# An 11-slot weight ring: neighbouring experts stored interleaved and loaded by one transfer of 4 MB, quarters stored in arrays of their own

**Profile.** The page is one execution under the profiler, slowest core; times in us unless marked ns, Lnnn a source line. Parts: engine busy times, 40 slices in busy tenths (PEclk is TensorE's granted clock), DMA queues, the critical chain, the costliest instruction groups (busy, mean ns, idle before and its releaser), DMA issues.

```text
span 1157.6 us, 11865 instructions
## 1 busy us (share of the span) xinstructions
PE 909.7 (79%) x5070; PEld 402.1 (35%) x5070; DVE 271.8 (23%) x706; ACT 181.5 (16%) x418; POOL 22.8 (2%) x34
## 2 busy tenths in 40 slices
PE   8999976676767676688999998686766676766996
PEld 6865331222122222132488553131312122211333
DVE  4744311001010101010734361010101010101056
ACT  2233210101010101010324241010101001100121
POOL 0001000000000000000200100000000000000011
PEclk9999998889798989789999999888888878887998
DMA  9984899999999999999994189999999999999951
GB/s 353 406 352 162 357 428 427 429 428 427 427 427 428 427 427 428 427 421 401 386 416 188 61 311 427 429 427 427 429 427 427 430 427 427 429 427 424 415 225 37
DMA packets 52076, 439.32 MB, mean 380 GB/s; under 512 B 3890, under 2 KB 5554, under 8 KB 29490
## 3 DMA queue, kind: packets, MB, share of 16 engines
q1 hardware_dynamic: 50514, 436.86, 90.8%
q10 hardware_dynamic: 1120, 1.57, 0.4%
q0 software_dynamic: 384, 0.05, 0.0%
HBM read 437.42 MB, written 1.05 MB: 379 GB/s over the span
## 4 chain that ended last, share of the span: by engine, by line
DMA 51%; PE 44%; DVE 3%; SPq 1%; issue 1%; ACT 0%; DVEq 0%
DMA ring<-in_w_down 18%; DMA ring<-in_w_gate 16%; DMA ring<-in_w_up 15%; PE bank L1282 13%; PE bank L1062 7%; PE bank L1070 6%; PE bank L1320 6%; PE bank L1181 5%; PE bank L1268 3%; PE bank L1155 1%; SPq L364 1%; PE bank L1172 1%; DMA ring<-in_w_in_a 1%; DVE acc L936 1%; PE bank L1218 1%
## 5 line engine op out<-in xcount | busy, mean ns | idle before, releaser
L1282 PE MATMUL bank<-ring,scratch 128*32 128x512 f32 x2048 | 305.3, 666 | 106.9 <-DMA ring<-in_w_up 67.1
L1320 PE MATMUL bank<-ring,scratch 128*32 128x512 f32 x1024 | 172.7, 715 | 80.5 <-DMA ring<-in_w_down 69.7
L1282 PEld LDWEIGHTS bank<-ring,scratch 128*32 128x32 f32 x2048 | 70.5, 119 | 299.2 <-issue 153.5
L1320 PEld LDWEIGHTS bank<-ring,scratch 128*32 128x32 f32 x1024 | 37.9, 127 | 203.2 <-DMA ring<-in_w_down 101.7
L936 DVE TENSOR_TENSOR acc<-acc,bank 128x512 f32<-128x512 f32 x60 | 39.5, 677 | 283.5 <-PE bank L1352 283.5
L1268 PE MATMUL bank<-scratch,h 128*128 128x128 f32 x512 | 71.6, 289 | 26.4 <-DVE acc L936 19.1
L1268 PEld LDWEIGHTS bank<-scratch,h 128*128 128x128 f32 x512 | 62.9, 197 | 61.1 <-issue 57.6
L1062 PE MATMUL bank<-hT,ring 128*128 128x256 f32 (+2 forms) x464 | 83.2, 336 | 0.9 <-DMA ring<-in_w_in_a 0.9
L553 ACT ACTIVATE scratch<-bank,cols_ln 128x128 f32<-128x128 f32 x128 | 51.7, 454 | 200.7 <-PE bank L1268 199.3
L1062 PEld LDWEIGHTS bank<-hT,ring 128*128 128x128 f32 (+1 forms) x464 | 72.6, 189 | 9.6 <-ACT hT L463 1.5
L1070 PE MATMUL bank<-ring,hT 128*128 128x512 f32 (+1 forms) x208 | 70.5, 495 | 0.4 <-ACT hT L472 0.4
(11 more groups left out here) (155 smaller groups left out, 538.8 us busy)
## 6 DMA issues: line engine op xcount, KB each, us to landing
ring<-in_w_gate SPq DMA_DIRECT2D x64, 2048.0 KB, 31.8
ring<-in_w_up SPq DMA_DIRECT2D x64, 2048.0 KB, 35.3
ring<-in_w_down SPq DMA_DIRECT2D x64, 2048.0 KB, 35.9
ring<-in_w_ple_gate SPq DMA_DIRECT2D x4, 2048.0 KB, 24.0
ring<-in_w_in_a SPq DMA_DIRECT2D x3, 2048.0 KB, 17.3
ring<-in_w_o_a SPq DMA_DIRECT2D x2, 2048.0 KB, 21.2
ring<-in_w_q_b SPq DMA_DIRECT2D x2, 2048.0 KB, 20.0
ring<-in_w_o_b SPq DMA_DIRECT2D x2, 2048.0 KB, 20.9
```

Source lines behind the costliest of these rows:

```text
L1282: ins = mm(o[lane, :], xgT[:, k, lane], expert_row(S, first_slot, kind, quarters, e, k), start=(k == 0), stop=(k == GATE_ROWS - 1))
L1320: return mm(bank[4 + half_][lane, :], midT[:, k, lane], expert_row(S, c, DOWN, in_quarters(DOWN, place), e, k)[:, half_ * 512:(half_ + 1) ...
```

**Old kernel.**

- median of 3 runs: 1158.76 us (1158.33 to 1160.61)
- the profiled execution: 1159.76 us, span 1157.6 us
- TensorE busy (matmuls): 909.7 us, 79%
- VectorE, ScalarE busy: 271.8 us, 181.5 us
- moved by DMA: 439.32 MB in 52076 packets, mean 380 GB/s
- chain that ended last: DMA 51%, TensorE 44%, VectorE 3%

**Computes.**

```python
def hier_moe(h, w_rg, b_rg, w_re, b_re, w_gate, w_up, w_down):
    ...                                   # top group, then top 2 experts of it, for each token
    def expert_block(args):
        xb, e = args
        return (jax.nn.silu(xb @ w_gate[e]) * (xb @ w_up[e])) @ w_down[e]
    ...                                   # weighted sum of each token's experts

def reference(x, p, ...):                 # DEPTH = 2
    for i in range(DEPTH):
        mix = dsa_attention(...) if i < N_A_LAYERS else moba_attention(...)
        h = layer_norm(ALPHA * h + mix, ln_g[i, 0], ln_b[i, 0])
        ffn = hier_moe(h, ..., w_gate[i], w_up[i], w_down[i])
        h = layer_norm(ALPHA * h + ffn, ln_g[i, 1], ln_b[i, 1])
        ple = (p[i] @ w_ple[i]) * jax.nn.sigmoid(h @ w_ple_gate[i])
        h = layer_norm(ALPHA * h + ple, ln_g[i, 2], ln_b[i, 2])
    return h
```

**Patch.** The host stores the matrices of experts 2i and 2i+1 interleaved by partition row, so that both together are one block with 32 KB for each partition. SyncE loads such a pair with one transfer into two neighbouring slots of the ring, once both slots are free; one semaphore count stands for both. Where a pair would run over the ring's end it is loaded as two singles. Single too are chunks 12 to 15 of a layer and the quarters, which come from two new arrays (`w_gate_first`, `w_down_last`) whose rows lie as the slots want them, 16 KB for each partition. The loads of a layer begin at chunks 0, 1, 2, 3, 4, 6, 8, 10, 12, 13, 14, 15, 16, 18, 20, ... and `w_ple` is issued ahead of chunk 12, behind the pair of chunks 10 and 11.

```diff
--- before.py
+++ after.py
@@ -56,6 +56,7 @@
 SLOT = 4096
 MORE_SLOTS = 8
 PAIR = 2 * GCH
+TOGETHER = 2
 assert PAIR % MORE_SLOTS == 0 and NGRP % 2 == 0
 
 Q0, K0, V0 = 0, D, D + KV
@@ -67,7 +68,7 @@
 
 
 def trunk(nc, x, p, w_in_a, w_o_a, w_kv, w_q_b, w_o_b, w_router, b_router,
-          w_gate, w_up, w_down, w_ple, w_pg, ln_g, ln_b, ln_cols, out):
+          w_gate, w_up, w_down, w_gate_first, w_down_last, w_ple, w_pg, ln_g, ln_b, ln_cols, out):
     with ExitStack() as ctx:
         def sb(name, shape, dt=F32):
             return ctx.enter_context(nc.sbuf_tensor(name, shape, dt))
@@ -241,6 +242,35 @@
         assert len(dense) - BEFORE[1] <= SLOTS
         ple_w = hT[:, :, :].rearrange("p k t -> p (k t)").rearrange("p (c n) -> p c n", c=PC)
 
+        def expert_loads():
+
+            loads, c = [], 0
+            while c < NGRP * GCH:
+                quarters = c < GATE_CHUNKS or c >= NGRP * GCH - DOWN_CHUNKS
+                one = quarters or SLOTS <= c < SLOTS + GATE_CHUNKS or c % TOGETHER
+                n = 1 if one else TOGETHER
+                loads.append((c, n))
+                c += n
+            return loads
+
+        LOAD_OF, arrivals = {}, [0] * SLOTS
+
+        def load_units(layer):
+
+            for c, n in expert_loads():
+                slot = (main[layer].turn + c) % SLOTS
+                yield from [(c, n)] if slot + n <= SLOTS else [(c + i, 1) for i in range(n)]
+
+        position = 0
+        while position < len(STREAM):
+            kind, i = STREAM[position]
+            for c, n in [(0, 1)] if kind == "dense" else load_units(kind):
+                slot = position % SLOTS
+                arrivals[slot] += 1
+                for at_ in range(position, position + n):
+                    LOAD_OF[at_] = (slot, arrivals[slot])
+                position += n
+
         def dense_slot(j):
             return ring[:, DENSE_AT[j] % SLOTS, 0:dense[j][1] * dense[j][2]].rearrange("p (k n) -> p k n", n=dense[j][2])
 
@@ -248,7 +278,8 @@
             landed_here(eng, DENSE_AT[j])
 
         def landed_here(eng, position):
-            eng.wait_ge(landed[position % SLOTS], 16 * (position // SLOTS + 1))
+            slot, loads = LOAD_OF[position]
+            eng.wait_ge(landed[slot], 16 * loads)
 
         def ln_col(n, k, c):
             return cols_ln[:, n, k, c:c + 1]
@@ -349,19 +380,22 @@
             def load_dense(j):
                 sp.dma_start(dense_slot(j), dense[j][0]).then_inc(landed[DENSE_AT[j] % SLOTS], 16)
 
-            def load_expert(S, layer, first_group, c, place=MIDDLE):
+            def load_expert(S, layer, first_group, c, place=MIDDLE, n=1):
 
                 kind, j = divmod(c % GCH, LANES)
                 w, rows_each = (w_gate, w_up, w_down)[kind], ROWS_OF[kind]
-                e0 = (first_group + c // GCH) * LANES
-                slot = ring[:, (S.turn + c) % S.slots, :]
+                pair0 = (first_group + c // GCH) * (LANES // TOGETHER)
+                s = (S.turn + c) % S.slots
                 if in_quarters(kind, place):
-                    each = rows_each // LANES
-                    src = w[layer, e0:e0 + LANES, :, :].rearrange("e (p r) f -> p e r f", r=rows_each)
-                    src, slot = src[:, :, j * each:(j + 1) * each, :], slot.rearrange("p (e r f) -> p e r f", e=LANES, r=each)
+                    src = (w_gate_first, None, w_down_last)[kind][layer, j, :, :]
+                    slot = ring[:, s, :]
+                elif n == TOGETHER:
+                    src = w[layer, pair0 + j // TOGETHER, :, :, :].rearrange("p e f -> p (e f)")
+                    slot = ring[:, s:s + n, :].rearrange("p n f -> p (n f)")
                 else:
-                    src = w[layer, bass.ds(e0 + j, 1), :, :].rearrange("e (p r) f -> p (e r f)", r=rows_each)
-                sp.dma_start(slot, src).then_inc(S.landed[(S.turn + c) % S.slots], 16)
+                    src = w[layer, bass.ds(pair0 + j // TOGETHER, 1), :, j % TOGETHER, :].rearrange("q p f -> p (q f)")
+                    slot = ring[:, s, :]
+                sp.dma_start(slot, src).then_inc(S.landed[s], 16)
 
             def slot_free(position):
 
@@ -385,8 +419,10 @@
             for layer in range(DEPTH):
                 S, M = main[layer], more[layer]
                 start = BEFORE[layer] + layer * NGRP * GCH
-                for c in range(NGRP * GCH):
-                    if c == SLOTS:
+                units = list(load_units(layer))
+                behind_first = next(c for c, _ in units if c >= SLOTS)
+                for c, n in units:
+                    if c == behind_first:
                         sp.wait_ge(router_dot, TB * layer + TB)
                         sp.dma_start(ple_w, w_ple[layer].rearrange("(k p) n -> p k n", p=P)).then_inc(small_in, 16)
                     if c == (NGRP - 1) * GCH:
@@ -401,8 +437,9 @@
                                         sp.wait_ge(M.used, r * (NGRP * GCH) + i * PAIR + (m + 1))
                                         load_expert(M, layer, i * 2, m)
                             sp.wait_ge(M.used, MORE_SLOTS + (ROUNDS - 1) * NGRP * GCH)
-                    slot_free(start + c)
-                    load_expert(S, layer, 0, c, FIRST if c < GCH else LAST if c >= (NGRP - 1) * GCH else MIDDLE)
+                    for i in range(n):
+                        slot_free(start + c + i)
+                    load_expert(S, layer, 0, c, FIRST if c < GCH else LAST if c >= (NGRP - 1) * GCH else MIDDLE, n)
 
                 for j in range(BEFORE[layer], BEFORE[layer + 1]):
 
@@ -1387,7 +1424,7 @@
                             turn(event + 2, 2, 1)
 
 
...
 
 
 def kernel(**inputs):
@@ -1405,6 +1442,13 @@
     of_event = np.concatenate([by_rows[:, :, :1], by_chunks[:, :, 1:]], axis=2).reshape(P, 3 * DEPTH, 2, KC)
     inputs["ln_cols"] = np.concatenate([of_event, by_chunks[:, :, 0]], axis=1)
     inputs["b_router"] = np.concatenate([inputs["b_router_group"], inputs["b_router_expert"]], axis=1)[None]
+    gate = inputs["w_gate"].reshape(DEPTH, NE, P, LANES, SLOT // LANES)[:, :LANES]
+    inputs["w_gate_first"] = gate.transpose(0, 3, 2, 1, 4).reshape(DEPTH, LANES, P, SLOT)
+    down = inputs["w_down"].reshape(DEPTH, NE, P, LANES, SLOT // LANES)[:, NE - LANES:]
+    inputs["w_down_last"] = down.transpose(0, 3, 2, 1, 4).reshape(DEPTH, LANES, P, SLOT)
+    for name in ("w_gate", "w_up", "w_down"):
+        w = inputs[name].reshape(DEPTH, NE // TOGETHER, TOGETHER, P, SLOT)
+        inputs[name] = w.transpose(0, 1, 3, 2, 4)
     arrays, args = {}, []
     for name in INPUTS:
         a = np.ascontiguousarray(inputs[name])
```

More of the change, by code:

```diff
@@ L1387, in _ @@
                             turn(event + 2, 2, 1)
-INPUTS = ["x", "p", "w_in_a", "w_o_a", "w_kv_shared", "w_q_b", "w_o_b", "w_router", "b_router", "w_gate", "w_up", "w_down", "w_ple", "w_ple_gate", "ln_g", "ln_b", "ln_cols"]
+INPUTS = ["x", "p", "w_in_a", "w_o_a", "w_kv_shared", "w_q_b", "w_o_b", "w_router", "b_router", "w_gate", "w_up", "w_down", "w_gate_first", "w_down_last", "w_ple", "w_ple_gate", "ln_g", "ln_b", "ln_cols"]
 def kernel(**inputs):
```

**Outcome.** The kernel now needs 1.2% more time.

The changed kernel takes 1173.4 us (median of 4 runs, 1171.8 to 1174.1) against 1159.0 us before (median of 4 runs): ratio 1.012, 95% interval 1.0103 to 1.0138, so it is slower by 14.4 us. The profiled execution took 1171.77 us, its span is 1169.6 us.

What follows compares the result with a forecast made beforehand. The prediction took the DMA engines to set the pace in both layers' expert stream, 4.9 us per 2 MB expert. It summed +12.7 - 5.3 - 1.8 = +5.6 us to 1164.4 us, between 1157 and 1171.

Steps and rivals of the forecast that it cites:

- chunk 10 and w_ple issued behind the first gate product, both layers: At the wait for the first gate product, delayed transfers fall into the full stream: 14.7 us less about 1 per layer, +12.7.
- pieces of 32 KB instead of 16: In each layer's expert stream, some 70 paired experts load at 431 GB/s, 0.8% less time: 5.3 us saved in all.
- last down quarters from their own array: The eight last down quarters, 5.13 us each in 4 KB pieces, take 4.90 in 16 KB pieces: 1.8 us saved.
- The moved loads: Chunk 10 moves from 106.9 to 120.0 us with w_ple behind the pair; the second layer waits likewise: +12.7 us.
- The gains: Expert stream at 431 GB/s saves 5.3 us; last down quarters, at 409 GB/s in 4 KB pieces, save 1.8 us.
- Nothing starves: Pairs elsewhere wait for two kinds of product too, but four or five loads stay outstanding; no time charged.

**Why the prediction was wrong.**

It forecast 1164.4 us (between 1157 and 1171), slower by 5.6; the kernel took 1173.4, slower by 14.4. The direction was right, the size was not, and the time lies above the range. Its terms, each against a run:

| term | forecast | measured | by which runs |
|---|---|---|---|
| chunk 10 and w_ple issued behind the first gate product, both layers | +12.7 us | +13.4 | 1165.3 with the pair of chunks 10 and 11 kept, 1151.9 with it as singles (p in 2 KB pieces in both) |
| pieces of 32 KB instead of 16 | -5.3 us | -5.5 | 1165.3 with them, 1170.8 with 4 MB transfers in 16 KB pieces (TensorE waits for p in neither) |
| last down quarters from their own array | -1.8 us | -1.3, the remainder | 1158.7 for the kernel before, 1151.9 for the changed one without its two costs: 6.8, less 5.5 |
| load of p behind larger pieces | not in the sum | +8.1 | 1173.4 for the changed kernel, 1165.3 with p in 2 KB pieces |

13.4 + 8.1 - 6.8 = 14.7 us, against 14.4 measured. Each term is a difference of two medians, and the runs of one kernel lie up to 3.1 us apart, so tenths mean little. With `p` left in 1 KB pieces, loading chunks 10 and 11 singly gave back 13.0 us. The 1.3 us of the quarters are a remainder within this spread.

- **The moved loads (held).** The prediction charged 12.7 us for loading chunks 10 and 11 together, with the load of w_ple behind them. A pair is issued when the later of its two slots comes free. Slot by slot, chunk 10 waited for a slot of the output projection (106.9 us) and chunk 11 for the first gate product (120.0 us); as a pair both go at 120 us, and the 1 MB of w_ple after them, at 120.6 instead of 110.9. The DMA engines' busy share at 117 to 119 us fell from 0.10 to 0.00, and the work pushed behind the wait fell into a stretch where they are busy throughout. That is the larger half of the loss.
- **The gains (held as rates, and for the stream as time).** The stream went from 428 to 431 GB/s, as worked out from the times of pieces of 4 KB and 16 KB, and the last down quarters from 409 to 426.
- **"Nothing starves", as four or five loads stay outstanding (held for the weights).** The DMA share stayed at 1.00 from 130 to 500 us.
- **The step that failed: larger pieces were counted only as a gain to their own queue.** The sum looked at one queue and left out the other load that shares the 16 DMA engines with it. The 256 KB of `p`, the per-layer input, come on ScalarE's queue in the last group of each layer, in 16 pieces of 1 KB on each engine. In layer 0 they landed 17.1 us after issue before and 27.0 us after the change; TensorE, which had been served in time, stood 7.53 us for them, did the next two steps at a lower granted clock (0.50 from 525 to 530 us, 1.9 us more), and after that the layer ended behind TensorE's own work and no longer at the last weights. Before, p's 17.1 us were covered by other work, so it stood in no list of waits; its slack was only about 2.5 us (issued at 497.6 us, landed at 514.7, wanted at 517.2).

What shows the cause: landings of `p` in layer 0 go by the number of its pieces on each engine times the time of one piece of the stream, 0.61 us for 16 KB and 1.22 us for 32 KB.

| p pieces on each engine, stream pieces | product | landed after |
|---|---|---|
| 16, 16 KB (kernel before) | 9.8 us | 17.1 us |
| 16, 16 KB in transfers of 4 MB | 9.8 us | 17.5 us |
| 8, 32 KB | 9.8 us | 16.9 us |
| 16, 32 KB (the changed kernel) | 19.5 us | 27.0 us |
| 32, 16 KB (kernel before, p in 512 bytes) | 19.6 us | 26.0 us |

The landings lie 6.4 to 7.7 us above the products. Bytes, the size of the transfer and the moved loads make no such difference (with chunks 10 and 11 loaded singly it landed after 26.2 us, and with `p` in 2 KB pieces besides after 17.1). The Trainium skill, "DMA: Bandwidth & Descriptors", section "Queues, rings and completion order", says that each DMA engine goes round its queues and takes from each a packet, which it puts at typically 9 to 17 descriptors. The turns agree with the table; the number taken at a turn does not: here the traces show one. In layer 0 the 256 pieces of `p` moved from 503.0 to 513.6 us before the change and from 505.9 to 525.7 after it, beside about as many pieces of the stream. If one piece of the stream stands between every two of `p`, the starts of `p`'s pieces follow each other on an engine at the time of one piece of both, 0.66 us before and 1.26 us after, and the 16 engines with 16 pieces each give 240 such steps. In the trace's record of single pieces, 361 pairs of starts lie 0.65 to 0.67 us apart before (another 0.02 us of distance holds 116 in the median), and 301 lie 1.25 to 1.27 us apart after (65 in the median), so 245 and 236 more than chance gives.

In layer 1 the landing hardly grew (15.6 to 15.9 us), and TensorE did not wait. There SyncE issued three loads for the up matrices of the last group instead of two (a pair that crossed the ring's end was split), so what `p` shared the engines with was mostly in 16 KB pieces: while `p` moved, the stream's queue moved 4.51 MB in 287 pieces, against 8.16 MB in 292 pieces in layer 0. No run changed the split, and none changed the quarters' arrays alone.

The main cause of the measured 14.4 us is thus double: the pair across the first gate product with w_ple behind it (13.4 us), and the load of `p` that takes turns with pieces twice as large (8.1 us), against 6.8 us of real gains. With both costs removed the kernel took 1151.9 us, 0.58% less than before.

**What to carry to other kernels.**

A transfer that fills two slots is issued at the later of their two release times: lay out the release times of every pair, and keep single the one that spans a long wait, and everything queued behind it. When the pieces of a stream grow, list every small load on other queues that runs beside it; a load of n pieces on each engine lands later by about n times the added time of one stream piece, so store such loads in as few pieces as possible. A load that stands in no list of waits can have a slack of 2.5 us, as here; take it from its issue, landing and first use.

**What the runs showed of the hardware.**

- Two queues shared the DMA engines one piece in turn, by pieces and not by bytes: the same 256 KB landed after 17.1 us or 26.0 us beside the same stream, by whether it had 16 or 32 pieces on each engine.
- The fixed part of a piece, worked out as 9 ns from 4 KB at 409 GB/s and 16 KB at 428 GB/s, carried over to 32 KB: 431 GB/s forecast, 431 measured, and 428 again with the same 4 MB transfers in 16 KB pieces.
- TensorE stood 7.53 us for `p`, and its granted clock fell from 1.00 to 0.50; two steps behind the wait took 9.71 us instead of 7.77.
